# Two issuers for the weight stream: every second chunk of the feed-forward stage issued by ScalarE

**Profile.** One profiled execution on the slowest core, in us unless ns is written; L12 is line 12 of the kernel. 1 busy time (PEld: TensorE's weight loads), 2 busy tenths in 40 slices (PEclk: granted clock), 3 DMA queues, 4 the chain that ended last, 5 costly groups with the idle time before them and its releaser, 6 DMA issues.

```text
span 961.1 us, 13606 instructions; the slowest of 8 cores (958.3 to 961.1 us)
## 1 busy us (share of the span) xinstructions
PE 914.6 (95%) x5538; PEld 686.2 (71%) x5538; DVE 597.9 (62%) x618; ACT 545.7 (57%) x689; POOL 89.3 (9%) x139
## 2 busy tenths in 40 slices
PE   3899999999999999999999999999999999989975
PEld 2688988999889988888888656666666666545543
DVE  4874743443333333435252499998988897877884
ACT  4845733333323232424332489888888887777773
POOL 2000000000101110100100002210010101110201
PEclk9999999999999999999999999999999999999997
DMA  8879877589995266366376899999999999999980
GB/s 273 274 195 241 220 193 215 149 228 231 205 244 160 92 204 215 117 220 186 126 240 222 274 297 288 343 344 336 337 336 336 337 339 338 339 339 334 341 286 27
DMA packets 34083, 240.75 MB, mean 250 GB/s; under 512 B 5182, under 2 KB 5356, under 8 KB 7832
## 3 DMA queue, kind: packets, MB, share of 16 engines
q1 hardware_dynamic: 30404, 227.81, 76.6%
q0 software_dynamic: 3616, 12.07, 4.2%
HBM read 237.48 MB, written 19.12 MB: 267 GB/s over the span
## 4 chain that ended last, share of the span: by engine, by line
PE 76%; DMA 17%; DVE 4%; ACT 2%; issue 1%; SPq 0%; ACTq 0%; DVEq 0%
DMA w_raw<-in_w_up 10%; PE unit_a L490 5%; PE unit_b L490 5%; PE unit_b L491 5%; PE unit_a L491 5%; PE unit_a L492 5%; PE unit_b L492 5%; DMA w_raw<-in_w_down 3%; DMA w_raw<-in_w_own 3%; PE unit_a L467 3%; PE unit_a L468 3%; PE unit_a L469 3%; PE unit_b L467 3%; PE unit_b L468 3%; PE unit_b L469 3%; PE own L467 2%
## 5 line engine op out<-in xcount | busy, mean ns | idle before, releaser
L1273 DVE TENSOR_TENSOR w_low<-w_raw,w_high 128x1024 fp32r<-128x1024 f32 (+1 forms) x272 | 450.1, 1691 | 81.1 <-ACT w_high L943 80.1
L943 ACT ACTIVATE w_high<-w_raw 128x1024 fp32r<-128x1024 f32 (+1 forms) x272 | 379.6, 1431 | 204.7 <-PE unit_b L492 134.0
L490 PE MATMUL unit_a<-x_parts,w_high 128*128 128x260 f32 x416 | 119.2, 287 | 1.2 <-DVE w_low L1273 1.2
L490 PE MATMUL unit_b<-x_parts,w_high 128*128 128x258 f32 x416 | 120.0, 289 | 0.0
L491 PE MATMUL unit_a<-x_parts,w_high 128*128 128x260 f32 x416 | 118.1, 284 | 0.0
L491 PE MATMUL unit_b<-x_parts,w_high 128*128 128x258 f32 x416 | 118.1, 284 | 0.0
L492 PE MATMUL unit_a<-x_parts,w_low 128*128 128x260 f32 x416 | 117.5, 282 | 0.0
L492 PE MATMUL unit_b<-x_parts,w_low 128*128 128x258 f32 x416 | 116.8, 281 | 0.0
L1292 DVE TENSOR_TENSOR unit<-unit_b,inv_rms 128x258 f32<-128x258 f32 x27 | 11.5, 427 | 159.5 <-PE unit_b L492 159.4
L490 PEld LDWEIGHTS unit_a<-x_parts,w_high 128*128 128x128 f32 x416 | 78.7, 189 | 6.1 <-issue 4.8
L490 PEld LDWEIGHTS unit_b<-x_parts,w_high 128*128 128x128 f32 x416 | 78.2, 188 | 3.3 <-issue 3.2
(11 more groups left out here) (342 smaller groups left out, 1381.1 us busy)
## 6 DMA issues: line engine op xcount, KB each, us to landing
w_raw<-in_w_up SPq DMA_DIRECT2D x88, 1024.0 KB, 21.3
w_raw<-in_w_down SPq DMA_DIRECT2D x44, 1024.0 KB, 30.6
w_raw<-in_w_units SPq DMA_DIRECT2D x28, 1024.0 KB, 8.0
w_raw<-in_w_own SPq DMA_DIRECT2D x20, 1024.0 KB, 7.4
w_raw<-in_w_out SPq DMA_DIRECT2D x12, 1024.0 KB, 6.0
out_k_moved<-in_cache_k SPq DMA_DIRECT2D x14, 584.0 KB, 11.0
out_v_moved<-in_cache_v SPq DMA_DIRECT2D x14, 584.0 KB, 13.4
x_raw<-in_x_t SPq DMA_DIRECT2D x4, 1036.0 KB, 15.6
```

Of the source, the lines that this page charges most:

```text
L490: pe.matmul(out, WH[s][:, w], XH[:, k, t], start=k == 0, stop=False)
L943: act.activation(WH[part][:, n], RAW[slot][:, n], ACT.Copy).then_inc(hi_done, 2 // len(pieces(c)))
L1273: dve.tensor_tensor(WL[part][:, n], RAW[slot][:, n], WH[part][:, n].bitcast(F32), ALU.subtract).then_inc(lo_done, 2 // len(pieces(c)))
```

**Old kernel.**

| what | before |
|---|---|
| median of 2 runs | 963.67 us (962.94 to 964.4) |
| profiled execution: its own time / span of its slowest core | 962.91 / 961.1 us |
| spans of the 8 cores | 958.3 to 961.1 us |
| busy share of the span | PE 95%, VectorE 62%, ScalarE 57% |
| bytes on SyncE's queue (q1) | 227.81 MB |
| mean granted TensorE clock, by core | 0.989 to 0.994 |

**Computes.**

```python
def conv_ffn(x, conv_s0, w_up, w_conv, b_conv, w_down):
    t = x.shape[1]
    u = x @ w_up                       # 2048 x 11264
    u_ext = jnp.concatenate([conv_s0.astype(u.dtype), u], axis=1)
    c = b_conv
    for j in range(CONV_W):
        c = c + w_conv[j] * u_ext[:, j:j + t]
    a, val = jnp.split(c, 2, axis=-1)
    y = (jax.nn.silu(a) * val) @ w_down   # 5632 x 2048
    return y, u_ext[:, t:]
...
h = x + jnp.concatenate([o_a, o_b], axis=-1) @ w_out
f, conv_new = conv_ffn(rms_norm(h, g_ffn_norm), conv_s0, w_up, w_conv, b_conv, w_down)
return rms_norm(h + f, g_final)
```

**Change tried.** A test `by_act(c)` picks every odd chunk from `UP_C + 16` = 80 on, 58 of the 132 chunks of the stage. SyncE leaves them out, and ScalarE issues them on its own DMA queue with the same source, buffer and semaphore. In iteration c, after the high part of chunk c+3, ScalarE waits until the low part of chunk c+1 is done and issues the chunk that takes its buffer, if it is one of the odd ones. `source` only moves out of SyncE's function. SyncE's later load of the final gains `g_final` stays where it was, behind its own weight loads.

```diff
+def by_act(c):
+
+    return c >= UP_C + 16 and c % 2 == 1
...
         load(2)
         for c in range(3, CHUNKS):
-            load(c)
+            if not by_act(c):
+                load(c)
...
+        def load_behind(c):
+
+            for n in range(c + 1, CHUNKS):
+                if by_act(n) and RING[n][2] == c:
+                    act.wait_ge(lo_done, 2 * (c + 1))
+                    act.dma_start(RAW[RING[n][0]][:, :], source(n)).then_inc(w_in[RING[n][0]], 16)
+
+        assert all(RING[n][2] > UP_C for n in range(UP_C + 16, CHUNKS) if by_act(n))
         for c in range(UP_C, CHUNKS):
             for n in split_at(c):
                 hi(n)
+            load_behind(c + 1)
             i, kc = panel_at(c)
```

More of the change, by code:

```diff
@@ L381, in build, with source @@
     block.__enter__()
+    def source(c):
+        if c < OUT_C:
+            kind, n, kc = ORDER[c]
+            return A["w_own"][n, kc] if kind == "own" else A["w_out"][kc, n] if kind == "out" else A["w_units"][n]
+        if c < UP_C:
+            return A["w_out_late"][c - OUT_C]
+        what, i, kc = FFN[c - UP_C]
+        if what == "up":
+            return A["w_up"][i // 2 + i % 2 * (NG // 2), kc]
+        return A["w_down"][i]
     @block.sync
@@ L387, in load_x @@
             sp.dma_start(XRAW[:, 4 * i:4 * i + 4, :], A["x_t"][:, 4 * i:4 * i + 4, :]).then_inc(x_in[i], 16)
[L389 to L398, removed]
         def load(c):
```

**Predicted.** The prediction took the DMA engines as the limit from 600 to 925 us. It summed 963.7 us, 2 for the start and 1.5 for the end to about 967 us, range 959 to 979.

**Effect.** About level: a run takes 0.29% more time than it did.

| | before | with the change |
|---|---|---|
| median | 963.09 us (15 runs) | 965.83 us (16 runs) |
| ratio to before | 1 | 1.0029, 95% interval 1.002 to 1.0038 |

The kernel became 2.8 us slower by the ratio (2.7 by the medians): within 2%, and outside the uncertainty of the measurement. In the profiled execution of the changed kernel two cores of one die were disturbed (spans 981.9 and 978.6 us at a granted clock of 0.959 and 0.964), so its rows are read on core 1 of the other die, the core of the rows of before; it took 963.2 us against 961.1.

What follows compares the result with a forecast made beforehand.

Steps and rivals of the forecast that it cites:

- The DMA engines bound the stage and a second queue adds no bandwidth: From 600 to 925 us: DMA busy share 1.00 at 334 to 343 GB/s; the second queue uses the same 16 engines.
- Issuing was never what SyncE waited for: Weight stage: the issuer waited for buffers, 256 us on VectorE's low parts, while an issue takes 0.33 us.
- The start: Near 600 us: ScalarE issues about two chunks (6 us) late, which may idle the DMA engines 1 to 3 us once.
- The end: End of the stage: two chunks share bandwidth and the 560 KB final gains no longer stand behind all weights, 1 to 2 us.
- 2% more bandwidth: Over 325 us: two open queues fill gaps between packets, giving 6.5 us back, hence 960 us; no separate chance given.
- 4% less: Weight stage: interleaving two streams costs 4% of bandwidth, ending near 980 us; no separate chance given.
- a blocked ScalarE: Weight stage: a full queue blocks ScalarE (SyncE's longest issue took 7.55 us), ending near 980 us; no separate chance given.

**Why the prediction was right, and which of its terms were mis-sized.**

The main cause of the measured 2.8 us: while two queues share one set of DMA engines each chunk lands about 1.8 us later than it would from one queue, with the same bytes moved, and the chunks that mattered on most cores are 191 and 192, behind whose high parts ScalarE's copies of the last panel stand. With the last 32 chunks given back to SyncE alone the kernel took 968.75 us against 970.66 for the change on the same chip, 1.9 us less, and the ratio to the kernel before (968.32 us) fell from 1.0026 to 1.0009; in its trace the landings move forward by 1.8 us right where the second queue closes, on every core by 1.5 to 2.1 us. What is left for everything else is 0.4 us in the medians and 0.9 us by the ratio, whose interval (0.9999 to 1.002) includes none. The one part of it that has a size of its own is the start of the stage, where the changed kernel moved some 0.37 MB less, 1.1 us of transfer; 1.8 and 1.1 us make 2.9 against the 2.8 measured.

- **The DMA engines bound the stage and a second queue adds no bandwidth.** Right. Before and after, 338 GB/s from 640 to 900 us at a DMA share of 1.00. The Trainium skill, "DMA: Bandwidth & Descriptors", section "Issuing engines are not separate DMA queues", says that DMAs started by the scalar and sync engines run on the same 16 engines and interleave, and that more issuers save only issue time; this trace agrees, with 338 GB/s either way and issue time that no one was waiting for.
- **Issuing was never what SyncE waited for.** Right: its waits were for VectorE's low parts before, and are after (10.2 and 12.4 us at the longest). ScalarE's 58 issues of 0.33 us did not hold TensorE back where it was the busiest engine: from 700 to 750 us it is fully busy with 227 matmuls in both kernels.
- **The start, forecast as 1 to 3 us of idle DMA engines, 2 in the sum.** Right mechanism, and the term that was mis-sized: about half of the 2 us. The change moved 0.37 MB less than before from 560 to 640 us, 1.1 us of transfer, and with ScalarE issuing only the first 16 of its chunks, with all that is lost at the start, the kernel took 967.86 us against 967.48, a ratio of 1.0005 whose interval (0.9993 to 1.0017) includes 1. How near the edge it was shows in the kernel whose issues came one chunk later still: 224 GB/s from 580 to 600 us where the change has 300, and 976.44 us against 967.48.
- **The end, forecast as 1 to 2 us for sharing and for the final gains, 1.5 in the sum.** The size is about right, and of its two reasons it is the sharing that counts: 1.9 us came back with one queue for the last 32 chunks. Holding the final gains back until the last chunk had landed gave a ratio of 1.0019 (1.0008 to 1.0031) against 1.0026; up to 1 us, not shown. With the gains behind all weights in both, the kernel with two queues to the end took 970.12 us and the one with a single queue from chunk 112 on 967.86.
- **The ways to a much other time: 2% more bandwidth, 4% less, or a blocked ScalarE.** None came. Bandwidth was level at 338 GB/s, ScalarE's longest issue was 0.393 us, and SyncE's longest fell from 7.55 to 0.328 us.
- **What the prediction did not see** is how much order can cost without an idle DMA engine. It priced the sharing at 1 to 2 us and otherwise asked only whether the engines had work. When ScalarE started at chunk 112, with a backlog on SyncE's queue, the kernel took 976.58 us against 967.48 with 337 GB/s and a share of 1.00: ScalarE's chunks landed 16 us after issue and waited to be used, SyncE's took 36 us. The Trainium skill, "DMA: Bandwidth & Descriptors", section "Queues, rings and completion order", says that each DMA engine goes round robin among the queues that have work; this agrees, since the short queue got through its loads in less than half the time. The change escapes it: it starts where few loads are in flight (medians of 11.4 and 11.7 us from issue to landing on core 1, 575 to 610 us), and against the kernel before its odd and even chunks land level, within 0.8 us of each other from chunk 90 on as means of the undisturbed cores. With ScalarE's issues one chunk later still the odd ones land some 3 us behind the even ones, so this balance hangs on the chosen lateness; the prediction had not worked it out, and here it was lucky.

The sum was 963.7 + 2 + 1.5 = 967 us against 965.83 measured: 3.5 us forecast, 2.8 found, with the start too large. How what is left beside the sharing, at most 0.9 us by the ratio, divides between the start, the gains and ScalarE's issues stays open, as does whether the 1.8 us belong to the second queue alone or in part to its later issues.

**What to carry to other kernels.**

Before a stream is split over two queues, ask what the issuer waits for and whether the DMA engines are idle; where it waits for buffers and the engines are full, as here at a DMA share of 1.00, the split had nothing to win, and it changed the order in which things land. If it is split, start the new queue where the old one is nearly empty, or its loads overtake the ones that are needed first, and give the last part of the stream back to one queue. The chunk whose landing matters may not be the last one, as chunks 191 and 192 of 196 here: look for the load that an in-order engine must take before the work of the final chain.

**What the runs showed of the hardware that was not expected.**

- A queue that starts late keeps its lead. With ScalarE issuing from chunk 112 on, its loads landed after a median of 16 us and SyncE's after 35 to 36 us from 700 to 925 us (core 1), on the same DMA engines at full share, for over 200 us. Each queue got the same bytes, 21.8 MB from 700 to 830 us.
- Closing a second queue gives a step back at once: 1.9 and 1.8 us in the landings within a few chunks, in two kernels and on all eight cores, at a DMA share of 1.00 on both sides.
- SyncE's issue instruction took up to 7.55 us where one queue held all of the loads in flight, and never more than 0.328 us where it held half. In the kernel in which ScalarE issued only the 16 odd chunks up to 111, SyncE's issues took up to 6.61 us again from 700 to 830 us. That wait ran inside the time in which the DMA engines were full, and its going brought nothing.
- A load issued one chunk later for every second chunk took the DMA share from 0.93 to 0.80 in the lean 20 us at the start on core 1, and the kernel took 976.44 us against 967.48 before, 9.0 us more, of which the change itself is 2.5 to 2.8: with few loads in flight, here 11 us from issue to landing, lateness of one issuer turned into idle engines at once.
